# Conditioning groups of a hybrid decoder step issued inside the HGRN output and mLSTM numerator steps

## The chip, the cores and the metric

The kernel runs on one core of one Trainium2 chip. The metric is the device time of one execution in microseconds (us); lower is better. Times of the kernel are medians of runs. The profile and the trace are of one execution, and times in the trace count from the start of its span.

## The reference, cut to what matters

One inference step of a one-layer decoder trunk, for a prompt of 256 tokens and 8 sample sequences of 4 tokens, 288 token columns together, with a model width of 2048:

```python
mod = silu(c) @ ada_w + ada_b                     # 9 condition vectors, 6 x 2048 outputs
sh1, sc1, g1, sh2, sc2, g2 = split(mod, 6)
h = rms_norm(x) * (1 + sc1) + sh1
proj = h @ w_in                                   # 2048 -> 18448
o_hg, S_new = hgrn2_chunked(...)                  # 16 heads
h_ml, C_new, n_new, m_new = mlstm_chunked(...)    # 8 heads
x = x + g1 * (merged @ w_out)
h = rms_norm(x) * (1 + sc2) + sh2
x = x + g2 * conv_ffn(h)
y = rms_norm(x, final_norm_w)
```

`mod`, the conditioning, depends on nothing but `c`, so its product with `ada_w` can be worked off anywhere before its parts are used. Of the operands, all are float32.

## The kernel before

**The stream.** The large products go through TensorE (PE) as a stream of chunks. A chunk is 512 rows by 256 columns of a weight matrix. SyncE (SP) loads it into one of four `raw` buffers (L619), ScalarE (ACT) rounds it to a high part `whi` (L1256), VectorE (DVE) takes the rest as a low part `wlo` (L1689), and PE multiplies the parts with those of the activations: 24 matmuls of 288 columns (L770 to L772). ACT and DVE work three chunks ahead of PE (`LEAD = 3`): ACT starts on chunk n+3 when PE has finished chunk n-1 (L1255), DVE follows ACT (L1688). SP loads chunk n when DVE has finished chunk n-4 (L629). Four chunks make a block in a PSUM bank pair, which ACT evicts.

**The stages.** `w_in` is streamed in nine stages. While PE streams the columns of one group of heads, it works off the recurrent steps of the group before, between the four parts of a chunk. The stages around the change are four of HGRN2 and four of mLSTM. In this text they are called hg1, hg2, hg3 (40 chunks each, HGRN heads 0 to 11 are worked off in them), ml0 (32 chunks, HGRN heads 12 to 15) and ml1, ml2, ml3 (32 chunks, two mLSTM heads each).

**Steps and due times.** Each engine has a written table of the steps of a head and the chunk, counted from the head's turn, in which each is issued (`HG_DUE`, `HG_DUE_PE`, `ML_DUE`, `ML_DUE_PE`, L232 to L235). Turns are at chunks 2, 11, 20, 29 in hg1 to hg3 (`HG_TURNS`), 2, 9, 16, 23 in ml0 (`HG_TURNS_ML`), 0 and 16 in ml1 to ml3 (`ML_TURNS`). On PE a step is issued whole, behind the first quarter of its chunk (`turns`, L809; `chunk`, L777). The steps of one HGRN head that matter here:
- `u` on PE (turn + 3, L1005 to L1017): eight sums of outer products; two of the eight lie in the upper half of the PSUM bank `ab`.
- `state` on DVE (turn + 3, L1916 to L1925): eight dependent operations over these sums, and then a memset that zeroes the upper half of `ab` and counts `u_zero`. In DVE's order it stands behind the low part of chunk n+3 (L1720 to L1722).
- `o` on PE (turn + 5, L1018 to L1039): six full-width matmuls, seven products into 32-partition column groups (L1026), eight into column groups of 8 columns (L1033), and then two full-width ones, `Ks` by `VM` (L1038).
- `ss` on ACT, `y` and `snew` on DVE, `yT` on PE (turn + 5, 6, 6, 7): the normalised output and the new state.

An mLSTM head has, among others, the step `num` (turn + 6, L1079 to L1098), which ends with eight products into column groups (L1095).

**Conditioning groups.** `ada_w` is also cut into chunks of 512 by 256. One such chunk on PE is `ada_chunk` (L792 to L797): four matmuls of the 32 condition columns by 256 weight columns, each into a 32-partition column group of `ab`'s lower half. Four chunks give one block of 256 outputs. Then ACT copies the sums (`ada_rows_of`, L1258), PE transposes them (`ada_turn`, L799 to L804), and DVE sums and adds the bias (`ada_block`, L1707 to L1711). Three blocks go into each stage, as groups of two or four chunks between chunks of the stream.

A string tells the order of each stage, "s" for a stream chunk and "a" for a conditioning chunk: `spread(total, places, group)` puts a group behind each of the given stream chunks (L67 to L71). All engines and SP walk the same string. hg1, hg2, ml1, ml2 and ml3 use fours (`BY_FOUR`), hg3 and ml0 pairs:

```python
HG_KINDS = spread(40, (6, 11, 18, 25, 30, 36), "aa")       # hg3
HG_ML_KINDS = spread(32, (1, 6, 11, 16, 21, 28), "aa")     # ml0
HG_KINDS_4 = spread(40, (11, 24, 36), "aaaa")              # hg1, hg2
ML_KINDS_4 = ("s" * 10 + "aaaa") * 3 + "ss"                # ml1 to ml3: behind chunks 9, 19, 29
```

**What a group waits for.** On PE (L864 to L872) its first chunk of a block waits until DVE has taken the block before, every chunk waits for `u_zero` of the last `u` issued, and for its load. The transposes of a block are issued behind the second stream chunk after its last group, and they too wait for `u_zero` of the last `u` issued:

```python
if k >= 2 and kinds[k - 2] == "a" and before(kinds, k - 1, "a") % 4 == 0:
    turned = a0 + before(kinds, k - 1, "a") // 4
    if sums_made[0]:
        pe.wait_ge(u_zero, sums_made[0] + 1)
    ada_turn(turned - 1, ab)
```

The step `u` in turn waits for ACT's copy and DVE's use of all that was issued before it (L1009, L1010).

**Loads of conditioning chunks.** SP issues them at their place in the string, behind the load of the stream chunk that they follow (L633 to L643). In the stages with pairs there are two buffers, `araw`: a load waits until PE has used the chunk two before it (`a_used`, L637), and all later loads of the stream wait behind it in SP's order. In the stages with fours there are four buffers.

Of the kernel before, what the change touches and what calls it, by code (L numbers as in the profile page):

```python
# [48 lines left out]
FREE = 1  # L49
# [4 lines left out]
KC = 4  # L54
# [16 lines left out]
    return "".join("s" * (b - a) + group for a, b in zip(ends, ends[1:])) + "s" * (total - 1 - ends[-1])  # L71


HG_KINDS = spread(40, (6, 11, 18, 25, 30, 36), "aa")
HG_ML_KINDS = spread(32, (1, 6, 11, 16, 21, 28), "aa")
ML_KINDS = "sssssaa" * 6 + "ss"
UP_KINDS = "s" * 16

# [15 lines left out]
ARING = 2  # L94

BY_FOUR = (1, 2, 5, 6, 7)
HG_KINDS_4 = spread(40, (11, 24, 36), "aaaa")
ML_KINDS_4 = ("s" * 10 + "aaaa") * 3 + "ss"


def a_slot(e):
# [63 lines left out]
UNITS = 8  # L165
# [49 lines left out]
A_HG = 16  # L215
# [44 lines left out]
def build(nc, x_prompt, x_sample, c_prompt, c_sample, state_hgrn, state_mlstm_C, state_mlstm_n, state_mlstm_m,  # L260
# [5 lines left out]
    with ExitStack() as ctx:  # L266
# [478 lines left out]
        def _(pe):  # L745
# [5 lines left out]
            def nothing():  # L751
                return iter(())
# [53 lines left out]
            now = [0]  # L806
            sums_made, turns_made, rows_made = [0], [0], [0]

            def turns(order, step, head, i):  # L809


                for k, j, _, o in order:
                    while now[0] < k:
                        yield
                    drain(step(j, o, head + j, i))
                    yield
# [25 lines left out]
            def stream(N, kinds, a0=None, steps=None, length=4, kt0=0, xparts=None, halves=None, start=False, ahead_of=None):  # L842

                steps = nothing() if steps is None else steps
                for k, kind in enumerate(kinds):
                    if kind == "s":
                        q = before(kinds, k, "s")
                        if ahead_of is not None:
                            ahead_of(q)
                        if start and q < EARLY:  # L850
                            continue
                        now[0] = q
                        b, s = place(q, length, start)
                        if start and q < PARTED:
                            pe.wait_ge(bank_free[q % 2], q // 2 + FREE)
                            chunk(q + 1, q, True, True, q % 2, xh, xl, KC * s, steps, 4 if q == EARLY else None)
                        else:
                            if s == 0:
                                pe.wait_ge(bank_free[b % 2], N[1] + b // 2 + (PARTED // 2 - PARTED // 8) * start + FREE)
                            if xparts is not None and b == 0:  # L860
                                pe.wait_ge(xlo, xparts + s + 1)
                            chunk(N[0] + q + 1, q, s == 0, s == length - 1, b % 2, xh, xl, kt0 + KC * s, steps, halves if q == 0 else None)
                    else:
                        e = before(kinds, k, "a")  # L864
                        if e % 4 == 0:
                            pe.wait_ge(ada_free, UNITS + a0 - A_HG + e // 4 + FREE)
                        if sums_made[0]:
                            pe.wait_ge(u_zero, sums_made[0] + 1)
                        rows_made[0] = a0 - A_HG + (e + 1) // 4
                        g = before_a(a0) + e  # L870
                        pe.wait_ge(mixer_landed(g)[0], mixer_landed(g)[1] + 16 * a_turn(g))
                        ada_chunk(mixer_slot(g), e % 4 == 0, e % 4 == 3, ab, KC * (e % 4)).then_inc(a_used, 1)  # L872
                    if k >= 2 and kinds[k - 2] == "a" and before(kinds, k - 1, "a") % 4 == 0:
                        turned = a0 + before(kinds, k - 1, "a") // 4
                        if sums_made[0]:
                            pe.wait_ge(u_zero, sums_made[0] + 1)
                        ada_turn(turned - 1, ab)
                        turns_made[0] = turned - A_HG
                drain(steps)
# [99 lines left out]
            def hg_step(j, o, n, i):  # L979

                q, k, v = WQ[:, 0, j, :], WQ[:, 1, j, :], WQ[:, 2, j, :]
                if o == "tr":
                    pe.wait_ge(hg["vc"], 4 * i + 1)
                    pe.wait_ge(hg["snew"], n + FREE)
                    for t in range(2):
                        tr(R[:, 1, P * t:P * (t + 1)], v[:, P * t:P * (t + 1)])
                    yield
                    pe.wait_ge(hg["cp"], 2 * (i + 1))
                    for t in range(3):
                        x = mm(R[:, 0, P * t:P * (t + 1)], k[:, P * t:P * (t + 1)], q[:, P * t:P * (t + 1)], start=True, stop=True)  # L990
                        if t == 2:
                            x.then_inc(hg["sc"], 1)
                        if t:
                            yield
                    pe.wait_ge(hg["vc"], 4 * (i + 1))
                    tr(R[:, 1, TP:TPAD], v[:, TP:TPAD]).then_inc(hg["vt"], 1)
                    yield
                if o == "kt":
                    pe.wait_ge(hg["kh"], 7 * (n + 1))
                    pe.wait_ge(hg["out"], n + FREE)  # L1000
                    for t in range(3):
                        x = tr(R[:, 2, P * t:P * (t + 1)], KH[:, P * t:P * (t + 1)])
                    x.then_inc(hg["kt"], 1)
                    yield
                if o == "u":  # L1005
                    pe.wait_ge(hg["tok"], 2 * (n + 1))
                    pe.wait_ge(hg["pt"], n + 1)
                    pe.wait_ge(u_zero, n + 1)
                    pe.wait_ge(ada_rows, UNITS + rows_made[0])  # L1009
                    pe.wait_ge(ada_free, UNITS + turns_made[0] + FREE)  # L1010
                    sums_made[0] = n + 1
                    for c in range(NSUB):
                        r = slice(SUB * (c % 4), SUB * (c % 4 + 1))
                        x = mm(u_of(c), Kt[r, c // 4, :], Vt[r, c // 4, :], start=c % 4 < 3, stop=True, skip_group_check=True)
                        if c % 4 == 3:
                            x.then_inc(hg["u"], 1)
                            yield  # L1017
                if o == "o":  # L1018
                    pe.wait_ge(hg["state"], 8 * (n + 1))
                    for t in range(2):  # L1020
                        mm(R[:, 2, P * t:P * (t + 1)], PT[:, t, :], Vt[:, t, :], start=t == 0, stop=False, skip_group_check=True)
                    yield
                    mm(R[:, 2, TP:TPAD], PT[:, 2, :], Vt[:, 2, :], start=False, stop=False, skip_group_check=True)
                    for c in range(1, NSUB):
                        r = slice(SUB * (c % 4), SUB * (c % 4 + 1))
                        mm(R[r, 2, P * (c // 4):P * (c // 4 + 1)], qs[:, SUB * c:SUB * (c + 1)], Sst[:, c - 1, :], start=False, stop=False, skip_group_check=True)  # L1026
                        if c == 3:
                            yield
                    yield
                    pe.wait_ge(hg["s0"], 16 * (n + 1))  # L1030
                    for r in range(2):
                        for g in range(4):
                            x = mm(R[32 * g:32 * g + 2 * LS, 2, TP:TPAD], Qz[:, g, LS * r:LS * r + 2 * LS], S0[:, 2 * g + r, :], start=False, stop=r == 1, skip_group_check=True)  # L1033
                    x.then_inc(hg["o"], 1)
                    yield
                    pe.wait_ge(hg["vm"], n + 1)
                    for b in range(2):
                        mm(R[:, b, :], Ks[:, :], VM[:, 4 * b:4 * b + 4, :].rearrange("p a b -> p (a b)"), start=True, stop=True).then_inc(hg["us"], 1)  # L1038
                        yield  # L1039
                if o == "yT":  # L1040
                    pe.wait_ge(hg["y"], n + 1)
                    for t in range(3):
                        x = tr(R[:, 2, P * t:P * (t + 1)], Y[:, t, :])
                    x.then_inc(hg["yt"], 1)
                    yield


            def ml_step(j, o, n, i):
# [30 lines left out]
                if o == "num":  # L1079
# [13 lines left out]
                    for r in range(2):  # L1093
                        for g in range(4):
                            x = mm(R[32 * g:32 * g + 2 * LS, 2, 0:MV + 1], mQz[:, g, LS * r:LS * r + 2 * LS], C0[:, 2 * g + r, :], start=False, stop=r == 1, skip_group_check=True)  # L1095
                        if r:
                            x.then_inc(ml["num"], 1)
                        yield  # L1098
                if o == "yT":
                    pe.wait_ge(ml["y"], n + 1)  # L1100
# [1379 lines left out]
```

## Time and profile before

| what | value |
|---|---|
| median of 3 runs (lowest to highest) | 2231.81 us (2231.49 to 2232.9) |
| the profiled execution, its own time | 2232.91 us |
| its span, first to last instruction | 2231.2 us |
| PE busy with matmuls | 2179.2 us, 98% |
| DVE, ACT, POOL busy | 51%, 44%, 16% |
| mean granted TensorE clock | 0.993 |

The profiled execution's own time is 1.7 us more than its span, and 1.1 us above the median of the runs. A row of the timeline gives the start in us, the duration in us, the engine, the line of the kernel, the operation, the tiles and the count; in brackets stands idle time of the engine before it and what ended it. Matmuls overlap, so what an addition to PE costs is read from starts, not from durations.

### The profile page before, as it was taken

The page shows a single profiled execution, that of the slowest core. Times are in us where ns is not written, and L with a number is a line of the kernel's source. Part 1 is how long each engine was busy: PE and PEld are TensorE (multiplying, and loading weights), DVE is VectorE, ACT ScalarE, POOL GpSimd, SP SyncE. Part 2 cuts the span into 40 slices and gives each one's busy share as a digit, 9 for nine tenths or more (in the row PEclk, how much of TensorE's full clock was granted, in tenths as well). Part 3 has the DMA queues.
Part 4 walks back from the last instruction along what each step waited for, and adds up shares of the span by engine and source line. Part 5 has one row for each costly group of instructions (what it writes and reads, how often), then busy time and mean ns, then how long its engine had stood idle before and what let it go on. Part 6 is the DMA issues. An engine that isn't in the chain of part 4 may idle for free. (4 is left out here: it accounts for less than half of the span.)

```text
span 2231.2 us, 42202 instructions
## 1 busy us (share of the span) xinstructions
PE 2179.2 (98%) x17218; PEld 2057.1 (92%) x17218; DVE 1143.9 (51%) x1597; ACT 984.5 (44%) x1365; POOL 362.1 (16%) x525
## 2 busy tenths in 40 slices
PE   6899999999999999999999998999999999999997
PEld 3589999999999999999999987999999999999997
DVE  3356465564565544444445466555555555444443
ACT  3336563564454344454535335434444444433332
POOL 2000322332222331121212240000000000110000
PEclk9999999999999999999999999999999999999999
DMA  9987666666675767668676698555555555555553
GB/s 351 376 283 216 203 197 206 209 199 211 208 226 188 235 190 233 197 211 257 210 222 202 200 311 266 163 167 163 166 167 159 170 161 161 181 161 174 173 168 106
DMA packets 407411, 460.03 MB, mean 206 GB/s; under 512 B 14843, under 2 KB 379955, under 8 KB 406433
## 3 DMA queue, kind: packets, MB, share of 16 engines
q1 hardware_dynamic: 394192, 410.64, 58.8%
q0 software_dynamic: 12240, 46.03, 6.4%
q8 instruction: 109, 1.79, 0.3%
q10 hardware_dynamic: 833, 1.26, 0.2%
q14 instruction: 37, 0.30, 0.0%
HBM read 431.48 MB, written 26.39 MB: 205 GB/s over the span
## 5 line engine op out<-in xcount | busy, mean ns | idle before, releaser
L770 PE MATMUL ps<-xh,whi 128*128 128x288 f32 x3968 | 1190.0, 300 | 14.2 <-issue 7.2
L1689 DVE TENSOR_TENSOR wlo<-raw,whi 128x1024 fp32r<-128x1024 f32 x584 | 739.8, 1267 | 896.9 <-ACT whi L1256 894.8
L772 PE MATMUL ps<-xh,wlo 128*128 128x288 f32 x3968 | 1173.0, 296 | 0.0
L771 PE MATMUL ps<-xl,whi 128*128 128x288 f32 x3968 | 1172.8, 296 | 0.0
L1256 ACT ACTIVATE whi<-raw 128x1024 fp32r<-128x1024 f32 x584 | 616.6, 1057 | 756.3 <-PE ps L772 708.3
L770 PEld LDWEIGHTS ps<-xh,whi 128*128 128x128 f32 x3968 | 747.5, 188 | 54.8 <-issue 40.2
L771 PEld LDWEIGHTS ps<-xl,whi 128*128 128x128 f32 x3968 | 747.5, 188 | 0.7
L772 PEld LDWEIGHTS ps<-xh,wlo 128*128 128x128 f32 x3968 | 747.1, 188 | 0.0
L770 PE MATMUL ps<-ffh,whi 128*128 128x288 f32 x704 | 208.5, 296 | 0.0
L772 PE MATMUL ps<-ffh,wlo 128*128 128x288 f32 x704 | 208.0, 295 | 0.0
L771 PE MATMUL ps<-ffl,whi 128*128 128x288 f32 x704 | 207.9, 295 | 0.0
L770 PEld LDWEIGHTS ps<-ffh,whi 128*128 128x128 f32 x704 | 132.5, 188 | 0.3
L772 PEld LDWEIGHTS ps<-ffh,wlo 128*128 128x128 f32 x704 | 132.2, 188 | 0.0
L771 PEld LDWEIGHTS ps<-ffl,whi 128*128 128x128 f32 x704 | 132.1, 188 | 0.0
L2430 POOL COPY tails<-abuf 128x4 f32 x22 | 4.1, 188 | 419.1 <-ACT abuf L1624 419.1
L2320 POOL TENSOR_TENSOR S<-S,AC 128x1024 f32<-128x1024 f32 x16 | 32.3, 2019 | 133.1 <-PE R L1033 133.1
L2315 POOL TENSOR_TENSOR VM<-Vt,smask 128x1024 fp32r<-128x1024 f32 x16 | 35.4, 2211 | 85.9 <-issue 81.7
L1630 ACT ACTIVATE ffh<-yb 128x576 f32 (+1 forms) x22 | 15.1, 686 | 69.7 <-DVE yb L2110 69.7
L2103 DVE SCALAR_TENSOR_TENSOR acv<-abuf,par,acv 128x304 f32<-128x304 f32 x88 | 41.1, 529 | 0.0
L2425 POOL COPY abuf<-cst 128x16 f32 x44 | 21.2, 513 | 99.6 <-DVE acv L2103 91.0
L1259 ACT ACTIVATE arows<-ab 128x256 f32<-128x256 f32 x26 | 10.0, 383 | 60.2 <-PE ab L796 58.4
L796 PE MATMUL ab<-araw,cs 128*32 128x256 f32 x544 | 36.4, 385 | 0.0
(423 smaller groups left out, 1631.3 us busy)
## 6 DMA issues: line engine op xcount, KB each, us to landing
raw<-in_w_in SPq DMA_DIRECT2D x288, 512.0 KB, 4.7
raw<-in_w_up SPq DMA_DIRECT2D x176, 512.0 KB, 3.6
raw<-in_w_down SPq DMA_DIRECT2D x88, 512.0 KB, 3.5
araw<-in_ada_w SPq DMA_DIRECT2D x74, 512.0 KB, 6.0
uraw_x<-in_ada_w SPq DMA_DIRECT2D x36, 512.0 KB, 10.1
raw<-in_w_out SPq DMA_DIRECT2D x32, 512.0 KB, 3.5
top<-in_ada_w SPq DMA_DIRECT2D x24, 512.0 KB, 8.1
afill<-in_ada_w SPq DMA_DIRECT2D x18, 512.0 KB, 7.4
```

Of the source, the lines that this page charges most:

```text
L770: mm(o, whi[:, s, kk, cols], hi[:, kt0 + kk, :], start=first and kk == 0, stop=False)
L771: mm(o, whi[:, s, kk, cols], lo[:, kt0 + kk, :], start=False, stop=False)
L772: x = mm(o, wlo[:, s, kk, cols], hi[:, kt0 + kk, :], start=False, stop=last and kk == KC - 1)
L796: x = mm(acc[32 * kk:32 * kk + 32, 0:CN], cs[:, kt0 + kk, :], weights[:, kk, :], start=first, stop=last)
L1256: A(whi[:, s], raw[:, s], ACT.Copy).then_inc(hi_done, 1)
L1259: A(arows0[:, :], acc[:, 0:CN], ACT.Copy).then_inc(ada_rows, 1)
L1630: A(ffh[:, bass.ds(2 * i, 2), :], yb[:, :, :], ACT.Copy).then_inc(ff_hi, 1)
L1689: TT(wlo[:, s], raw[:, s], whi[:, s].bitcast(F32), ALU.subtract).then_inc(lo_done, 1)
L2103: STT(acv[:, m, 0:AB - 2], abuf[:, m, w:w + AB - 2], cw[w][:, c1], acv[:, m, 0:AB - 2], ALU.mult, ALU.add).then_inc(ff_conv, 1)
L2315: G(VM[:, :, :], mid(Vt[:, 2, :], NS), rep_last(smask8[:, :, :].rearrange("p a b -> p (a b)"), P), ALU.mult).then_inc(hg["vm"], 1)
L2320: G(S0[:, :, :], S0[:, :, :], rep_last(AC[:, 3, j, :], P), ALU.mult).then_inc(hg["scaled"], 1)
L2425: x = nc.gpsimd.tensor_copy(seq(abuf[:, m, 2 + TP:AB], 2 + LS)[:, :, 0:2], cst[:, bass.ds(2 * i + m, 1), :].rearrange("p o (b j) -> p (o b ...
```

## The change

In each stream on PE, a conditioning group can now be issued before its place in the string is reached. When the stream comes to a stream chunk that is followed by a group, it first leaves a function in the list `inside`. Inside that chunk, the step `o` of an HGRN head calls it behind its column-group matmuls (L1033) and ahead of the two full-width ones, and the step `num` of an mLSTM head calls it behind its column-group matmuls (L1095). The whole group of two or four is then issued there, with the waits that it had. If no such step comes in the chunk, the group is issued behind the chunk, as before. The strings are changed: in hg1 and hg2 the groups follow chunks 16, 25, 34, in hg3 chunks 2, 7, 16, 21, 25, 34, in ml0 chunks 2, 7, 14, 18, 21, 28, in ml1 to ml3 chunks 6, 14, 22. `o` is due in chunks 7, 16, 25, 34 of hg1 to hg3 and 7, 14, 21, 28 of ml0, and `num` in chunks 6 and 22 of ml1 to ml3. So 20 of the 27 groups of these stages are issued inside a step, and seven behind a chunk: those at 2 and 21 in hg3, at 2 and 18 in ml0, and at 14 in each of ml1 to ml3. The code of the other engines and of SP is unchanged; their orders follow the new strings. The number of instructions is the same.

```diff
-HG_KINDS = spread(40, (6, 11, 18, 25, 30, 36), "aa")
-HG_ML_KINDS = spread(32, (1, 6, 11, 16, 21, 28), "aa")
+HG_KINDS = spread(40, (2, 7, 16, 21, 25, 34), "aa")
+HG_ML_KINDS = spread(32, (2, 7, 14, 18, 21, 28), "aa")
...
-HG_KINDS_4 = spread(40, (11, 24, 36), "aaaa")
-ML_KINDS_4 = ("s" * 10 + "aaaa") * 3 + "ss"
+HG_KINDS_4 = spread(40, (16, 25, 34), "aaaa")
+ML_KINDS_4 = spread(32, (6, 14, 22), "aaaa")
...
+            inside = []
+
+            def column_groups():
+                while inside:
+                    inside.pop()()
...
             def stream(N, kinds, a0=None, steps=None, length=4, kt0=0, xparts=None, halves=None, start=False, ahead_of=None):
                 steps = nothing() if steps is None else steps
+
+                def ada(k):
+                    e = before(kinds, k, "a")
+                    if e % 4 == 0:
+                        pe.wait_ge(ada_free, UNITS + a0 - A_HG + e // 4 + FREE)
+                    if sums_made[0]:
+                        pe.wait_ge(u_zero, sums_made[0] + 1)
+                    rows_made[0] = a0 - A_HG + (e + 1) // 4
+                    g = before_a(a0) + e
+                    pe.wait_ge(mixer_landed(g)[0], mixer_landed(g)[1] + 16 * a_turn(g))
+                    ada_chunk(mixer_slot(g), e % 4 == 0, e % 4 == 3, ab, KC * (e % 4)).then_inc(a_used, 1)
+
+                done = [0]
+
+                def group(k):
+                    while done[0] <= k < len(kinds) and kinds[k] == "a":
+                        ada(k)
+                        k += 1
+                        done[0] = k
+
                 for k, kind in enumerate(kinds):
                     if kind == "s":
+                        if kinds[k + 1:k + 2] == "a":
+                            inside.append(lambda k=k: group(k + 1))
                         q = before(kinds, k, "s")
...
                     else:
-                        e = before(kinds, k, "a")
...
+                        column_groups()
...
                             x = mm(R[32 * g:32 * g + 2 * LS, 2, TP:TPAD], Qz[:, g, LS * r:LS * r + 2 * LS], S0[:, 2 * g + r, :], start=False, stop=r == 1, skip_group_check=True)
                     x.then_inc(hg["o"], 1)
+                    column_groups()
                     yield
                     pe.wait_ge(hg["vm"], n + 1)
...
                         if r:
                             x.then_inc(ml["num"], 1)
+                            column_groups()
                         yield
```

## Rows read from the trace of the kernel before

**Rows 1.** The page, busy time of the engines.

```profile
PE 2179.2 (98%) x17218; PEld 2057.1 (92%) x17218; DVE 1143.9 (51%) x1597; ACT 984.5 (44%) x1365; POOL 362.1 (16%) x525
```

**Rows 2.** Timeline of PE: a group of four in hg1, a pair in hg3.

```profile
277.62 0.29 PE L772 MATMUL ps<-xh,wlo 128*128 128x288 f32 x1
277.84 1.07 PE L796 MATMUL ab<-araw,cs 128*32 128x256 f32 x16
...
279.94 0.29 PE L771 MATMUL ps<-xl,whi 128*128 128x288 f32 x1
...
566.15 0.29 PE L772 MATMUL ps<-xh,wlo 128*128 128x288 f32 x1
566.37 1.07 PE L796 MATMUL ab<-araw,cs 128*32 128x256 f32 x16
...
567.61 0.29 PE L771 MATMUL ps<-xl,whi 128*128 128x288 f32 x1
```

**Rows 3.** Timeline of PE: column-group matmuls of an `o` step in ml0.

```profile
782.39 0.53 PE L1026 MATMUL R<-Sst,rstd 128*32 128x128 f32 x11
782.65 0.27 PE L1033 MATMUL R<-S,Qz 128*8 128x128 f32 x1
782.74 0.28 PE L1026 MATMUL R<-Sst,rstd 128*32 128x128 f32 x3
```

**Rows 4.** Waits of PE: us in total, times, longest us.

```profile
PE R L1014 <- DVE mod L1711: 0.6, 4, 0.2
```

**Rows 5.** Waits of SP's queue: us in total, times, longest us.

```profile
SPq L643 <- PE ab L796: 88.2, 16, 11.0
```

**Rows 6.** Timelines of PE, SP, POOL, ACT behind two pairs, in hg3 and ml0.

```profile
686.77 0.40 PE L770 MATMUL ps<-xh,whi 128*128 128x288 f32 x1
...
687.43 2.46 SPq L619 DMA_DIRECT2D raw<-in_w_in  x3
...
693.63 1.06 ACT L1256 ACTIVATE whi<-raw 128x1024 fp32r<-128x1024 f32 x1 [2.24 <-DMA raw<-in_w_in]
...
766.36 0.40 PE L770 MATMUL ps<-xh,whi 128*128 128x288 f32 x1
...
767.31 0.90 POOL L2300 DMA_DIRECT2D S<-in_state_hgrn  x1 [2.73 <-DMA out<-Sst]
...
775.36 1.06 ACT L1256 ACTIVATE whi<-raw 128x1024 fp32r<-128x1024 f32 x1 [3.24 <-DMA raw<-in_w_in]
```

**Rows 7.** Timeline of DVE: the zeroing behind a state step, in ml0 and hg3.

```profile
780.69 0.27 DVE L1925 MEMSET ab<- 128x256 f32 x1
...
636.71 0.27 DVE L1925 MEMSET ab<- 128x256 f32 x1
```

**Rows 8.** Timeline of PE: starts of chunks 22, 23, 24 of hg3, chunk 21 of ml0.

```profile
626.93 0.29 PE L770 MATMUL ps<-xh,whi 128*128 128x288 f32 x1
...
630.12 0.29 PE L770 MATMUL ps<-xh,whi 128*128 128x288 f32 x1
...
634.15 0.29 PE L770 MATMUL ps<-xh,whi 128*128 128x288 f32 x1
...
780.84 0.29 PE L770 MATMUL ps<-xh,whi 128*128 128x288 f32 x1
```

**Rows 9.** Waits of PE, as rows 4: three with long single waits.

```profile
PE ps L770 <- issue: 7.2, 4, 3.4
PE ps L770 <- DVE xl L1756: 5.3, 1, 5.3
...
PE R L749 <- DVE mWQ L1964: 2.4, 2, 1.6
```

**Rows 10.** Stretches behind them: length; PE, PEld, DVE, ACT, POOL busy; clock; DMA; GB/s.

```profile
41.40:48.10 6.70, 3.05 (x13) 3.05 (x14) 5.22 (x5) 5.01 (x7) 0.00 (x0) 0.50 1.04 420
...
1355.50:1362.20 6.70, 5.63 (x23) 5.66 (x24) 5.45 (x6) 6.64 (x12) 0.56 (x1) 0.50 1.12 363
...
1218.10:1224.00 5.90, 5.90 (x46) 5.90 (x47) 3.81 (x7) 2.19 (x5) 0.34 (x1) 1.00 0.55 177
```

More of the change, by code:

```diff
@@ L863, in stream @@
                     else:
-                        e = before(kinds, k, "a")
[L865 to L872, printed above, removed]
+                        column_groups()
                     if k >= 2 and kinds[k - 2] == "a" and before(kinds, k - 1, "a") % 4 == 0:
```

## The prediction

> **What bounds the kernel now.** I read the page first: PE is busy for 98% of the span, and the next engine, DVE, for half of it [rows 1]. So what PE pays at a change of work is paid by the whole, and so is each new gap on PE; time on another engine counts only where PE waits for it. Then the timeline of PE at a conditioning group, for what a group costs beyond its own matmuls; then the waits of SP, the timelines behind two pairs and behind a state step, for what the new places make late; last the longest waits of PE with the clock behind them. All of it is reckoned from starts. A stream chunk takes 626.93 to 630.12, 3.19 us [rows 8], 0.133 us for each of its 24 matmuls.
>
> **Saving 1: the way in and out of a group.** A group of four stands between the matmuls that start at 277.62 and 279.94 [rows 2]: 2.32 us, of which two pitches (0.27) would have passed without it, so it costs 2.05. A pair, from 566.15 to 567.61, costs 1.19. Two more chunks cost 0.86; a group therefore pays 2.05 - 2 x 0.86 = 0.33 however long it is. Behind the column groups of `o` and `num`, PE has come into column groups and must leave them once anyway. What the trace doesn't show is the step from the 8-column products to the 32-column ones of a group. The upper bound of the saving is the whole 0.33; the lower keeps the way in, 277.84 - 277.62 - 0.13 = 0.09 us, and saves 0.24. I take the upper, since the nearest row changes between 32 and 8 columns and back within 0.1 us, in the steady step of such products [rows 3]. 20 of the 27 groups are issued inside: 20 x 0.33 = 6.6 us saved (lower end 4.8). The Trainium skill, page "TensorEngine Tiling (Array Packing)", Key Properties, says that a change of the tiling mode drains TensorE and a change of tile alone does not; by it the saving would be the upper end if both widths are one mode, and the lower if they are two.
>
> **Saving 2.** Four `u` steps wait for DVE's use of a block whose transposes stand one chunk ahead of them, 0.6 us in all [rows 4]. With the new strings no transposes stand in the two chunks ahead of a `u`: 0.6 us saved.
>
> **Cost 1: PE waits for `u_zero` at two transposes.** Pairs have two buffers, so SP holds the load of a pair until PE has used the pair before, and every later load of the stream with it; SP was held by PE's groups for 88.2 us in 16 waits, at no cost to PE [rows 5]. Places of pairs behind the stream were five chunks apart or more. Now two lie nearer, each behind a pair that is issued late, behind its chunk: in hg3 21 and 25, in ml0 18 and 21. In hg3 the load of stream chunk 26 leaves SP only when PE has used the pair behind chunk 21, that is about T, the start of chunk 22. How long that takes stands in rows 6: behind a pair that ended at 686.77 the next load of the stream was issued 0.66 us later, and ACT, which waited for that DMA, started on it at 693.63, T + 6.86. Behind the other pair it was 775.36 - 766.36 = 9.00, with a state load of POOL issued at 767.31 beside it. I take 6.86: POOL loads a head's state a few chunks behind the `o` of the head before, and T is the sixth chunk behind that `o` in hg3 and the fifth in ml0, against the third in the row with 9.00. From ACT's start to the end of the zeroing (high part, low part, state step, memset) it is 775.36 to 780.69 + 0.27 [rows 6, 7], 5.60. In hg3 the low part of chunk 26 stands on DVE ahead of the state step of chunk 23, so `u_zero` comes at T + 12.46. The transposes of the block that ends with the pair behind 21 now fall behind chunk 23, the very chunk of that `u`, and wait for `u_zero`. PE is there after chunks 22 and 23 with one `u`: 626.93 to 634.15, T + 7.22 [rows 8]. It waits 5.24 us. In ml0 T is the start of chunk 19, the held load that of chunk 22, `u` in chunk 19, the transposes behind chunk 20: two chunks, one `u`, the same 5.24. Behind the waiting transposes stands all of PE's stream, so both are paid in full: 10.5 us. `o` waits for the same state step later and finds it done. At DVE the block's sums wait too, but three chunks are split ahead. Ends: with 9.00 each wait is 7.4; without any holding hg3 would still wait 636.98 - 634.15 = 2.8, and ml0 780.96 - 780.84 = 0.1 [rows 7, 8].
>
> **Cost 2: the clock behind these waits.** Behind a single idle time of 5.3 us [rows 9] the granted clock was 0.50 (1.2 of 2.4 GHz), and 13 matmuls took 3.05 us of work [rows 10] where 13 x 0.133 = 1.73 is the full rate: 1.3 us lost. Behind one of 3.4 us it was 23 in 5.63, 2.6 us lost. Behind one of 1.6 us the clock was 1.00. The new waits are nearest to the first: 2 x 1.3 = 2.6 us, at most 5.2, at least 0. The Trainium skill, page "TensorE: Matmul & The Clock Gate", Part 1, counts half of the throttled time as lost; by it the first row would give 1.5, and the sum 0.4 more.
>
> **Costed at nothing.** In `o`, `Ks` by `VM`, and with it `ss` on ACT and `snew` on DVE, comes later by the group, but so does the end of PE's chunk, and `yT` is two chunks on; without that cover each late `yT` would be a wait of tenths. POOL's scaling starts at the products ahead of the group, as before. ACT's copy of the sums finds the group done earlier in its chunk; DVE's sums stay behind the transposes. The loads of a four are issued at most one chunk after the four before is used, into idle buffers; those for ml1 come three chunks earlier than before and may wait for the last HGRN stores, while the stream is loaded several chunks ahead; if that cover went, one wait for a load, about 5 us. The chunk loads behind the pairs at 7 and 18 are late by less than a chunk and have no state step with transposes behind them.
>
> **Sum.** -6.6 - 0.6 + 10.5 + 2.6 = +5.9 us. The profiled execution took 2232.91, so 2238.8 for one like it; it lay 1.1 above the median, and the median becomes 2231.81 + 5.9 = 2237.7. A measurement of this kernel can tell about 0.2%, 4.5 us, from no change.
>
> **The rivals.**
> - *The transposes find `u_zero` done.* The late load decides: if ACT could start on it by T + 1.6 (7.22 - 5.60), there is no wait, and -7.2 leaves 2224.6, faster. For it: SP was held 16 times without PE waiting. Against it: both rows 6 show over 6 us, and no pairs stood so near. Chance 0.12.
> - *The load is no later than before.* Then the transposes of hg3 alone wait, 2.9 with ml0's tenth: -4.3, with half-rate work behind it -3.0: 2227.5 to 2228.8. Chance 0.10.
> - *A state load or store collides with the held load, or a group still pays its way in and out.* 9.00 twice adds 4.3, a longer half rate 2.6: up to 2244.6. No saving at all inside gives 2244.3: the change would then not do what it says; rows 3 speak against it. Chance 0.10.
> - *The clock stays at 2.4 GHz.* 2235.1; against it, rows 9 and 10. Chance 0.06.
>
> **How the numbers follow.** My forecast has the remaining 0.62, with a range of its own of 2234 to 2242 (saving 4.8 to 6.6, half rate 1.3 to 2.6 each, the held load some tenths either way). The range of 2228 to 2244 leaves out the first rival and the upper end of the third. Faster by over 0.2% (below 2227.3): the first rival and a little of the second, 0.15. Within it: the rest of the second, the fourth and the lower edge of the forecast, 0.20. Slower by over 0.2%, above 2236.3: 0.65.
>
> **What the changed profile would show.** The saving: between the column groups of `o` and `Ks` by `VM` a pair fills about 0.86 us and a four 1.7; if it takes 0.1 more each, the way in is paid. The waits: two idle times of about 5 us of PE ahead of transposes of `arows`, ended by DVE's memset at L1925, one behind chunk 23 of hg3 and one behind chunk 20 of ml0; ACT idle for the DMA of the stream just before each; granted clock 0.50 behind each. The `u` steps that waited for L1711 no longer do. If PE has no idle time there, or the idle ends on another engine, cost 1 is wrong, and the time falls under 2228.

## The result and the profile after

| | before | after |
|---|---|---|
| median of the runs, us | 2232.79 (5 runs, 2231.49 to 2232.9) | 2242.84 (5 runs, 2240.56 to 2243.88) |
| ratio | 1 | 1.0046, 95% interval 1.0035 to 1.0057 |
| profiled execution, us | 2232.91 | 2243.88 |
| its span, us | 2231.2 | 2242.1 |

The changed kernel is slower by 10.05 us. 2237.7 was forecast, in a range of 2228 to 2244: the sign and the main cause were right, the size fell 4 to 5 us short (+10.05 against +5.9, 2242.84 against 2237.7). The profiled execution is the longest of the five, 1.0 above their median. One of the eleven executions of the last kernel, e9, took 2802.78 us at a mean granted clock of 0.707, and its ratio leaves it out.

Behind the change, the line numbers of the changed file lie 24 to 26 higher: `u` is L1038, `o` L1045 to L1063, the zeroing L1951, ACT's rounding L1282, DVE's low part L1715, the `mod` operation L1737.

The page's first part, busy time of the engines (after): PE is busy as long as before to 0.2 us [rows 1], in a span that is 10.9 us longer; so new idle time of PE is the first thing to look for.

```profile
PE 2179.4 (97%) x17218; PEld 2064.1 (92%) x17218; DVE 1143.9 (51%) x1597; ACT 984.3 (44%) x1365; POOL 359.7 (16%) x525
```

Waits of PE (us in total, times, longest us), the changed kernel. The first row is new and has the largest total; the `u` steps that waited for DVE's `mod` operation [rows 4] are gone; the last has grown from 2.4 in two [rows 9] to 3.3 in three.

```profile
PE ab L749 <- DVE ab L1951: 10.7, 2, 5.5
...
PE R L749 <- DVE mWQ L1990: 3.3, 3, 1.8
```

The timeline of PE, SP, ACT and DVE at the two long waits, the changed kernel: chunk 22 of hg3 and chunk 19 of ml0 start (T), SP issues the held load of the stream, ACT starts on it, DVE zeroes, PE transposes (in brackets its idle time and what ended it).

```profile
626.71 0.40 PE L770 MATMUL ps<-xh,whi 128*128 128x288 f32 x1
...
627.37 0.51 SPq L619 DMA_DIRECT2D raw<-in_w_in  x1
...
633.74 1.06 ACT L1282 ACTIVATE whi<-raw 128x1024 fp32r<-128x1024 f32 x1 [4.75 <-DMA raw<-in_w_in]
...
639.07 0.27 DVE L1951 MEMSET ab<- 128x256 f32 x1
...
639.39 0.69 PE L749 MATMUL ab<-ident,arows 128*128 128x128 f32 x2 [5.20 <-DVE ab L1951]
...
778.84 0.40 PE L770 MATMUL ps<-xh,whi 128*128 128x288 f32 x1
...
779.50 1.06 SPq L619 DMA_DIRECT2D raw<-in_w_in  x2
...
786.17 1.06 ACT L1282 ACTIVATE whi<-raw 128x1024 fp32r<-128x1024 f32 x1 [6.81 <-DMA raw<-in_w_in]
...
791.50 0.27 DVE L1951 MEMSET ab<- 128x256 f32 x1
...
791.82 0.69 PE L749 MATMUL ab<-ident,arows 128*128 128x128 f32 x2 [5.50 <-DVE ab L1951]
```

ACT starts at T + 7.03 and T + 7.33; the zeroing follows 5.33 later in both (639.07 - 633.74, 791.50 - 786.17).

Stretches of the changed kernel (length; PE, PEld, DVE, ACT, POOL busy; clock; DMA; GB/s): two in each of the waits, with the work behind them, and one in hg1. A granted clock of 0.50 is 1.2 of 2.4 GHz. In hg3 the clock was down for the last 1.2 us of the wait, in ml0 for the last 3.4; behind the wait it stayed down for 5.6 and 3.3.

```profile
633.90:638.10 4.20, 0.30 (x3) 0.06 (x1) 3.09 (x7) 4.17 (x5) 0.00 (x0) 1.00 0.94 274
638.20:639.39 1.19, 0.00 (x0) 0.00 (x0) 0.97 (x3) 1.19 (x2) 0.17 (x2) 0.50 0.83 290
639.39:644.98 5.59, 5.58 (x24) 5.59 (x25) 3.31 (x4) 1.24 (x3) 0.49 (x3) 0.50 0.32 93
...
786.00:788.30 2.30, 0.33 (x3) 0.09 (x1) 1.04 (x1) 2.13 (x3) 0.00 (x0) 1.00 1.10 350
788.40:791.80 3.40, 0.00 (x0) 0.00 (x0) 3.02 (x11) 1.39 (x2) 0.00 (x0) 0.50 0.74 210
791.82:795.16 3.34, 3.34 (x14) 3.11 (x14) 2.51 (x4) 0.00 (x0) 0.00 (x0) 0.50 0.31 68
...
235.40:238.80 3.40, 3.40 (x16) 3.40 (x15) 0.00 (x0) 1.17 (x1) 1.89 (x3) 0.50 0.55 154
```

The timeline of PE at two `o` steps of hg1 in the changed kernel, the first without a group, the second with a group of four inside; the first and last row of each are the stream's matmuls around the step.

```profile
260.66 0.29 PE L772 MATMUL ps<-xh,wlo 128*128 128x288 f32 x1
...
263.13 0.29 PE L770 MATMUL ps<-xh,whi 128*128 128x288 f32 x1
...
294.16 0.30 PE L772 MATMUL ps<-xh,wlo 128*128 128x288 f32 x1
...
295.95 1.04 PE L796 MATMUL ab<-araw,cs 128*32 128x256 f32 x15
296.62 1.24 PE L796 MATMUL ab<-merged,cs 128*32 128x256 f32 x16
297.79 0.73 PE L1063 MATMUL R<-VM,Ks 128*128 128x512 f32 x2
298.36 0.29 PE L770 MATMUL ps<-xh,whi 128*128 128x288 f32 x1
```

The step takes 2.47 us without and 4.20 with the group. The group costs 1.73 inside and cost 2.05 behind a chunk [rows 2]: 0.32 to 0.33 saved.

Where the time went is seen by stage. Each length runs from the first stream matmul of a stage to that of the next, in the profiled execution of each kernel (us); the kernels from e1 on are the experiments of the next section.

| | hg1 | hg2 | hg3 | ml0 | ml1 | ml2 | ml3 |
|---|---|---|---|---|---|---|---|
| before | 153.93 | 154.07 | 155.05 | 129.34 | 125.88 | 125.97 | 125.97 |
| after | 154.23 | 152.82 | 161.61 | 135.52 | 125.32 | 125.59 | 126.21 |
| e1_both_places | 152.71 | 152.83 | 157.09 | 128.86 | 125.32 | 126.30 | 126.21 |
| e2_hg3_place | 152.73 | 152.85 | 157.07 | 135.56 | 125.32 | 126.31 | 125.75 |
| e3_behind_chunks | 153.70 | 153.84 | 162.81 | 138.12 | 125.96 | 126.75 | 126.69 |
| e4_loads_later | 152.72 | 152.85 | 160.88 | 135.17 | 125.33 | 125.33 | 125.33 |
| e5_near_transposes | 154.24 | 152.85 | 158.48 | 136.25 | 125.33 | 125.35 | 125.59 |
| e6_near_pairs | 154.22 | 152.83 | 162.23 | 134.86 | 125.32 | 126.38 | 125.53 |
| e7_filled_wait | 152.72 | 152.83 | 159.11 | 136.35 | 125.33 | 125.33 | 125.33 |
| e8_places_and_loads | 152.71 | 152.83 | 157.55 | 128.82 | 125.33 | 125.33 | 125.33 |
| e9_earlier_transposes | 152.72 | 153.02 | 154.05 | 128.83 | 125.32 | 125.33 | 125.33 |

hg2 shows the saving by itself, 1.25 us for three groups of four and a `u` wait; hg3 and ml0 lose 6.6 and 6.2. ml1 saves 0.56 with its two groups (2 x 0.33 = 0.65 was to be expected); ml2 saves 0.38, and ml3 is 0.24 longer. With the groups inside, hg1 is either 152.7 or 154.2: all eleven profiles have an idle time of 1.43 us at its start, and in three of the ten of changed kernels (after, e5, e6) the clock falls at its end or up to 1.5 us later, and 1.5 us go with it. In the seven others it stays at 1.00 with the same groups in hg1, and nothing that was moved stands ahead of it on PE; but there is one profile of the kernel before, so it is not shown that the clock falls there as often without the change.

### The profile page after: what moved, and what is told of

Read it like the earlier page. It is cut to its first block and busy times, and to the rows that moved or that the text cites. A ratio compares the mean times of both kernels' runs of the same rounds, so it can differ in the third digit from the quotient of the medians.

```text
span 2242.1 us, 42202 instructions
## 1 busy us (share of the span) xinstructions
PE 2179.4 (97%) x17218; PEld 2064.1 (92%) x17218; DVE 1143.9 (51%) x1597; ACT 984.3 (44%) x1365; POOL 359.7 (16%) x525
## 5 line engine op out<-in xcount | busy, mean ns | idle before, releaser
L1715 DVE TENSOR_TENSOR wlo<-raw,whi 128x1024 fp32r<-128x1024 f32 x584 | 737.4, 1264 | 913.0 <-ACT whi L1282 911.2
L1282 ACT ACTIVATE whi<-raw 128x1024 fp32r<-128x1024 f32 x584 | 616.6, 1057 | 760.5 <-PE ps L772 696.4
L1515 ACT ACTIVATE Y<-R 128x128 f32<-128x128 f32 x48 | 12.7, 274 | 52.0 <-PE R L1063 52.0
```

Of the source, the lines that this page charges most:

```text
L1282: A(whi[:, s], raw[:, s], ACT.Copy).then_inc(hi_done, 1)
L1515: A(Y[:, t, :], R[:, 2, P * t:P * (t + 1)], ACT.Square, scale=HSC, accum_out=ss3[:, t:t + 1]).then_inc(hg["ss"], 1)
L1715: TT(wlo[:, s], raw[:, s], whi[:, s].bitcast(F32), ALU.subtract).then_inc(lo_done, 1)
```

## The experiments

**Both places altered.** Theory: the loss is two waits of transposes for the zeroing, with half-rate work behind them. Rival: issuing inside delays the head's own steps wherever it is done.

```diff
-HG_KINDS = spread(40, (2, 7, 16, 21, 25, 34), "aa")
-HG_ML_KINDS = spread(32, (2, 7, 14, 18, 21, 28), "aa")
+HG_KINDS = spread(40, (2, 7, 16, 20, 25, 34), "aa")
+HG_ML_KINDS = spread(32, (2, 7, 11, 16, 21, 28), "aa")
```

> The changed kernel with two strings altered: hg3 has its pairs behind chunks 2, 7, 16, 20, 25, 34 (20 instead of 21), ml0 behind 2, 7, 11, 16, 21, 28 (11 and 16 instead of 14 and 18); all else is as changed. Theory (the loss is the two waits of transposes for the zeroed block, and half-rate work behind them): no pair stands four or fewer chunks behind a pair that is issued late, and transposes come ahead of the next u, so both idle times of PE of 5.2 and 5.5 us and the granted clock of 0.5 behind them are gone. hg3 falls by about 8 us, ml0 by about 7 (one group fewer inside there, 0.33, and a u wait of 0.2 back in each stage): about 2227.7, 5 us under the kernel before, of which 19 groups inside make 6.2 and new small waits in the mLSTM stages take back some 1.5. Rival (issuing inside delays the head's own steps, whatever the places): the waits move to other steps of these stages and the time stays over 2238.

Measured: 2231.05, ratio to before 0.9994 (0.9985 to 1.0003), no difference from before and 3.4 us above what was expected. ml0 went as expected, 128.86, 6.7 us shorter than after. hg3 fell by 4.5 instead of 8. The two long waits are gone, but `u` of chunk 23 waits 1.8 us for the `mod` operation in their place.

**hg3 alone altered.**

```diff
-HG_KINDS = spread(40, (2, 7, 16, 21, 25, 34), "aa")
+HG_KINDS = spread(40, (2, 7, 16, 20, 25, 34), "aa")
```

> Only the string of hg3 altered (pairs behind 2, 7, 16, 20, 25, 34); ml0 as changed. Theory: the wait and the half-rate stretch of hg3 go (5.4 and about 2.6 us, less 0.2 for a u wait that returns), those of ml0 stay at 5.6 and about 1.5: about 2234.9. If the two places were one loss (the second late because of the first), the wait of ml0 would change too.

Measured: 2239.2, ratio 1.0031 (1.002 to 1.0042), 4.3 us above what was expected, 3.3 of it in hg3. ml0 is what it is in after: the two places are two separate losses. The timeline of PE, DVE and POOL in hg3 shows what is late next:

```profile
628.36 0.38 PE L749 MATMUL ab<-ident,arows 128*128 128x128 f32 x2
...
631.31 0.39 PE L1038 MATMUL R<-Vt,lnms 32*128 32x128 f32 x3 [1.78 <-DVE mod L1737]
...
627.67 1.88 DVE L1925 COPY mid<-X 128x32 f32<-128x32 f32 x1
629.59 1.23 DVE L1927 TENSOR_TENSOR X<-X,mid 128x1024 f32<-128x1024 f32 x1
630.73 0.23 DVE L1730 TENSOR_REDUCE msum<-ab 128x18 f32<-128x72 f32 x1
630.99 0.18 DVE L1737 TENSOR_TENSOR mod<-msum,par 128x18 f32<-128x18 f32 x1
...
627.45 2.06 POOL L2341 TENSOR_TENSOR VM<-Vt,smask 128x1024 fp32r<-128x1024 f32 x1 [8.97 <-issue]
```

The transposes are done at 628.5, but DVE's sums stand behind a small copy and a wide operation of the next heads. The copy of 32 columns takes 1.88 us and ends with POOL's operation (629.55 and 629.51). At 201.00 in the kernel before, with no POOL operation beside it, it took 0.19; the difference of 1.69 is nearly the whole wait, though no run takes the collision away by itself. `u` writes the bank that DVE still has to read, so PE waits. In this stretch behind the wait the granted clock was 0.64:

```profile
631.30:635.90 4.60, 4.59 (x34) 4.48 (x35) 3.91 (x10) 3.21 (x4) 0.66 (x3) 0.64 0.64 191
```

**Places kept, all groups behind their chunks.**

```diff
                     x.then_inc(hg["o"], 1)
-                    column_groups()
...
                             x.then_inc(ml["num"], 1)
-                            column_groups()
```

> The changed kernel with the places kept, but every group issued behind its chunk, as before (the two calls in the output step and the numerator removed). Theory: each of the 20 groups pays its way in and out again, 20 x 0.327 = 6.5 us, and nothing else moves: both waits stay at 5.4 and 5.6 within a few tenths, time about 2249.3. Rival (the group inside is what makes the loads and the zeroed block late): the waits shrink and the time falls under 2243.

Measured: 2250.27, ratio 1.008 (1.0065 to 1.0096): 7.4 us above after in the medians, 6.9 in the spans, against 6.5. The price is cleanest where nothing else differs: hg2 is 1.02 longer for its three groups, ml1 0.64 for its two, 0.32 to 0.34 each. (In hg1 the half rate of after's profile hides it; in ml0 a new wait of 1.3 us for DVE's `merged` stands beside it.) The waits for the zeroing are 10.4 us in two. Being inside is worth what was priced and has no visible part in these waits; the places have.

**The first loads of ml1 to ml3 at their old place.**

```diff
+ML_LOADS_4 = spread(32, (9, 14, 22), "aaaa")
...
-                stage(ml_base(i), ml_kinds(i), win_v, ml_cols(i), A_ML + 3 * i)
+                stage(ml_base(i), ML_LOADS_4 if i else ml_kinds(i), win_v, ml_cols(i), A_ML + 3 * i)
```

> The changed kernel, but in ml1, ml2 and ml3 SP issues the four loads of the first group three chunks later, at their old place behind the load of chunk 9; PE uses them at the same place. Theory (the small waits ahead of the value transposes of ml2 and ml3, 0.26 and 0.88 us, come from these loads standing beside the stores of the state, so that the next state load leaves POOL later and meets DVE's casts): the stores land in about 5 us instead of 9 to 10, DVE's cast of 3.25 us in ml3 is back under 1 us, both waits go, about 1.1 us less than the changed kernel, 2241.7. Rival (they come from the group inside the numerator, or from the phase of the stage): both waits stay. A wait of PE for the loads themselves would show that three chunks are too late.

Measured: 2241.09, ratio 1.0039 (1.0023 to 1.0054). ml2 and ml3 are both 125.33, as ml1: 0.26 and 0.88 us gone. The timeline of SP, POOL, DVE and PE in ml3, first the changed kernel:

```profile
1088.20 1.06 SPq L643 DMA_DIRECT2D araw<-in_ada_w  x2
1089.37 1.38 SPq L643 DMA_DIRECT2D top<-in_ada_w  x2
...
1089.48 0.94 POOL L2393 DMA_DIRECT2D out<-C  x1 [17.21 <-DVE C L2029]
...
1101.17 0.92 POOL L2372 DMA_DIRECT2D C<-in_state_mlstm_C  x1 [5.31 <-DMA out<-Cp]
...
1102.26 2.67 POOL L2368 TENSOR_TENSOR mWG<-mSG 128x1152 f32<-128x1152 f32 x1
...
1101.73 3.25 DVE L1987 CAST mWQ<-kw 128x32 fp32r<-128x32 f32 x1
...
1105.44 0.96 PE L749 MATMUL R<-ident,mWQ 128*128 128x128 f32 x7 [0.68 <-DVE mWQ L1990]
```

and the kernel with the later loads:

```profile
1086.92 0.94 POOL L2394 DMA_DIRECT2D out<-C  x1 [17.22 <-DVE C L2030]
...
1093.80 0.92 POOL L2373 DMA_DIRECT2D C<-in_state_mlstm_C  x1 [0.48 <-issue]
...
1094.88 2.68 POOL L2369 TENSOR_TENSOR mWG<-mSG 128x1152 f32<-128x1152 f32 x1
...
1099.48 0.18 DVE L1988 CAST mWQ<-kw 128x32 fp32r<-128x32 f32 x1
```

From the store of the state to the next state load it is 11.7 us in the one and 6.9 in the other: beside the four conditioning loads the two stores land 9.2 and 9.9 us after their issue instead of 5.4 and 5.1, POOL waits for them (5.31 us), and the operation behind its load slides onto DVE's cast. The cast ends at 1104.98, POOL's operation at 1104.93. The mechanism expected named POOL's load; the operation behind the load is what the cast ends with. The cast begins 0.53 us ahead of that operation, while POOL still issues the load (1101.17 to 1102.09), so the load may have a part too.

The phase of the stages decides how much of this reaches PE, as the rival had it in part. In ml2 and ml3 of every kernel with the early loads this cast is drawn out, to between 1.99 and 3.42 us; with the later loads (e4, e8, e9) it is 0.18 in both stages of all three. PE loses only what lies above some 2.4 us: with casts of 1.99 and 2.27 both stages of e7 take 125.33 us, with 3.42 ml2 of e6 takes 126.38.

**Collision kept, held load removed.** The next two take the two parts of a wait apart, in hg3.

```diff
-HG_KINDS = spread(40, (2, 7, 16, 21, 25, 34), "aa")
+HG_KINDS = spread(40, (2, 7, 16, 21, 27, 34), "aa")
```

> Read in hg3 alone. Pairs behind 2, 7, 16, 21, 27, 34: the pair behind 25 goes to 27, so that no load is held behind the pair at 21, while the transposes stay behind chunk 23, the chunk of a u. Theory (two parts: the transposes stand in the chunk of that u, 2.8 us, and the held load makes the zeroing 2.5 us later): the wait falls from 5.4 to about 2.8 us and does not go. If the held load is all of it, the wait goes; if the place of the transposes is all of it, it stays at 5.4. The pair at 27 is behind its chunk and pays 0.33 again.

Measured: 2239.02 in one run. In hg3 the wait is 2.77 us, the size expected, so the place beside the `u` is one half of it and the held load the other:

```profile
636.78 0.69 PE L749 MATMUL ab<-ident,arows 128*128 128x128 f32 x2 [2.77 <-DVE ab L1951]
```

**Held load kept, transposes ahead of the `u`.**

```diff
-HG_KINDS = spread(40, (2, 7, 16, 21, 25, 34), "aa")
+HG_KINDS = spread(40, (2, 7, 16, 20, 24, 34), "aa")
```

> Read in hg3 alone. Pairs behind 2, 7, 16, 20, 24, 34: two pairs four chunks apart, so a load is held behind the pair at 20 as in the changed kernel, but the transposes come behind chunk 22, ahead of the u of chunk 23. Theory: ACT waits for the held load as before, the zeroing is late, and PE waits for nothing, since no transposes stand behind it: hg3 is 8 us shorter than in the changed kernel, less 0.5 for one pair behind its chunk and a u wait. If a held load stops PE by itself (the stream, or the output step), a wait of some us is left.

Measured: 2243.44 in one run, hg3 162.23, longer than in after. The expectation failed. The timeline of SP, ACT, DVE and PE:

```profile
625.73 13.93 SPq L619 DMA_DIRECT2D raw<-in_w_in  x6
...
632.41 1.06 ACT L1282 ACTIVATE whi<-raw 128x1024 fp32r<-128x1024 f32 x1 [7.10 <-DMA raw<-in_w_in]
...
633.50 1.23 DVE L1715 TENSOR_TENSOR wlo<-raw,whi 128x1024 fp32r<-128x1024 f32 x1 [4.74 <-ACT whi L1282]
634.64 1.88 DVE L1925 COPY mid<-X 128x32 f32<-128x32 f32 x1
...
637.95 0.18 DVE L1737 TENSOR_TENSOR mod<-msum,par 128x18 f32<-128x18 f32 x1
...
638.28 0.59 PE L1038 MATMUL R<-Vt,lnms 32*128 32x128 f32 x3 [6.46 <-DVE mod L1737]
```

The held load is that of chunk 25, which PE starts only at 647.37; what PE waits for is the block's `mod` operation, which stands in DVE's order behind the low part of that chunk. Of the 6.46 us, some 1.7 are again the copy beside POOL's operation, which stood from 634.42 to 636.47. A held load thus stops PE through whatever stands behind it on DVE: the zeroing in after, the sums here.

**The wait of hg3 filled with matmuls.**

```diff
+                        if a0 == A_HG + 9 and before(kinds, k + 1, "s") == 24:
+                            pe.wait_ge(bank_free[0], N[1] + 3 + FREE)
+                            for _ in range(41):
+                                mm(ps[:, 0, 0, 0:T], xh[:, 0, 0:P], xh[:, 0, 0:T], start=True, stop=True)
                         if sums_made[0]:
                             pe.wait_ge(u_zero, sums_made[0] + 1)
                         ada_turn(turned - 1, ab)
```

> The changed kernel, but in hg3 41 matmuls of 288 columns whose results are written over by the next chunk stand ahead of the two late transposes, so that PE works through the wait (41 x 0.133 = 5.5 us). Theory: the transposes start when they did, the granted clock stays at 1.0 behind them, and chunk 24 takes 3.2 instead of 5.6 us: hg3 is 2.4 to 2.9 us shorter, 2240.2. If the lower clock is not the idle time's doing, chunk 24 still takes over 5 us; if the filling is too long, the transposes start later by that.

Measured: 2239.96, ratio 1.0034 (1.002 to 1.0047). hg3 is 159.11, 2.50 us shorter than in after, with 41 matmuls more, which take 5.40 us from start to start of the transposes. The timeline of PE:

```profile
632.46 5.56 PE L902 MATMUL ps<-xh 128*128 128x288 f32 x41
637.86 0.38 PE L749 MATMUL ab<-ident,arows 128*128 128x128 f32 x2
```

and the stretch behind it (columns as above), at a granted clock of 1.00:

```profile
638.00:642.00 4.00, 4.00 (x33) 4.00 (x32) 3.30 (x4) 1.15 (x2) 0.09 (x1) 1.00 0.22 50
```

So the wait costs its own length, and its idleness 2.5 us more by the clock.

**Both places and the later loads.** The edits of e1 and e4 together.

> Both altered strings (hg3 with 20, ml0 with 11 and 16) and the later loads in ml1 to ml3 together. Theory: the sum of the two, about 2226.6, 6 us under the kernel before; the upper end of the saving (19 x 0.327 = 6.2 and two u waits of 0.2) is then reached but for 0.4 us in the first head of hg3 and ml0. Rival: if the place alone is worth less than 10 us, or the loads at their old place make PE wait, 2228 to 2230.

Measured: 2230.65, ratio 0.9989 (0.998 to 0.9998), 4.0 us above what was expected. ml0 to ml3 are as expected; hg3 has the `u` wait of e1 again, 2.3 us here.

**Transposes three chunks ahead of the `u`.** What was left told what to do: give DVE time for the sums. The kernel is that of the experiment before, and the edit stands against it.

```diff
-HG_KINDS = spread(40, (2, 7, 16, 20, 25, 34), "aa")
+HG_KINDS = spread(40, (2, 7, 13, 18, 25, 34), "aa")
```

> As the kernel with both strings and the later loads, but hg3 with its pairs behind 2, 7, 13, 18, 25, 34: the transposes of the middle block stand behind chunk 20, three chunks ahead of the u of chunk 23 instead of one, at the price of one group fewer inside (three of six). Theory (what was left in hg3 is the wait of that u for DVE's use of the transposed block, which DVE does late, and half-rate work behind it): no wait of u for that, granted clock 1.0 through the stage, hg3 about 1.0 us shorter than in the kernel before (3 x 0.327, less 0.2 of the first head, plus a u wait gone), 3.5 us shorter than with 20: about 2227.2. Rival (a late load behind the pairs at 13 and 18 makes a new wait): hg3 stays over 156 us.

Measured: median 2227.74, ratio 0.998 (0.9971 to 0.9989), against 2232.28 of the kernel before beside it: 4.5 us faster than before, and 15 faster than the change. 2227.2 was expected. hg3 is 154.05, 1.00 shorter than before, as expected, and its clock stayed at 1.00:

```profile
540.00:693.00 153.00, 153.00 (x1332) 146.36 (x1331) 88.26 (x117) 79.62 (x120) 44.14 (x57) 1.00 0.67 209
```

DVE has the block's `mod` operation done at 623.6, 4.8 us ahead of the copy that meets POOL, and `u` finds it done:

```profile
623.44 0.18 DVE L1738 TENSOR_TENSOR mod<-msum,par 128x18 f32<-128x18 f32 x1
...
628.38 1.88 DVE L1926 COPY mid<-X 128x32 f32<-128x32 f32 x1
```

## Why the prediction was right, and what it under-priced

| step | forecast, us | measured in the profiled execution, us |
|---|---|---|
| groups inside | -6.6 | -6.5 (20 x 0.32 to 0.33) |
| `u` waits gone | -0.6 | -0.9 (4 x 0.22) |
| waits for the zeroing | +10.5 | +11.0 |
| half rate behind them | +2.6 | +4.1 |
| costed at nothing | 0 | +1.8 |
| clock in hg1 | not in the sum | +1.5, in three of ten profiles |

The measured rows add up to 11.0; the seven stages of the table together are 11.1 longer than before. The median, 2242.84, lies in the stated range but above the 2234 to 2242 that the prediction gave its own forecast: the range was wide enough for terms that it did not have, and one of them, the clock in hg1, came by chance in this profile.

**Saving 1** was right at its upper end: the group inside takes 1.73 us, and four chunks at 0.43 make 1.72, so nothing is left for a step from 8 to 32 columns. The Trainium skill, page "TensorEngine Tiling (Array Packing)", Key Properties, says that a change of the tiling mode drains TensorE and a change of the tile alone does not; the trace agrees if products of 8 and of 32 columns count as one mode, which the page does not say.

**Saving 2**: such a `u` step takes 0.22 us longer from start to start, not the 0.15 of idle time that the waits show.

**Cost 1** was right in place, mechanism and nearly in size. PE stood 5.36 us longer than a pitch at 639.39 (from a last matmul at 633.90) and 5.65 at 791.82 (from 786.04), against 5.24 each. ACT started 0.2 and 0.5 later than the 6.86 taken from [rows 6], and the chain behind it was 5.33 + 0.27 long, the 5.60 of the sum. The bound without holding, 2.8 in hg3, is what e5 measured, 2.77. The rival by which the transposes would find the zeroing done fell at once; that in which the load comes no later fell with the held starts.

**Cost 2 is the term that was mis-sized.** It priced half rate from the stretch with 13 matmuls [rows 10] because that idle time was the nearest in length. In hg3 half rate lasted through nearly the whole of chunk 24: 22 matmuls with 0.24 us between them instead of 0.133, 2.4 us, and the transposes; e7, which takes only the idleness away, gives 2.50. In ml0 it was 1.6: the stage is 6.66 longer than in e1, which has one group fewer inside (0.33) and a `u` wait (0.22), and 5.65 of these 7.21 is the wait. Together they are 4.1 instead of 2.6. The idle times of the two are 0.3 us apart, but in hg3 the clock fell 1.2 us before the end of the wait, in ml0 3.4 us before it. For hg3 the other row of the same group, 23 matmuls and 2.6 us lost, was the better one; the length of the idle time ahead does not tell how long the half rate lasts behind it.

**"Costed at nothing" was the step that failed outright.** The text looked at whether the earlier conditioning loads of ml1 to ml3 would find buffers, and took the stream's lead as cover. The cover did hold: PE never waited for a load there. But the loads went out beside the state's stores, the state load behind those stores left POOL later, and POOL's next operation fell onto DVE's cast: 1.1 us in ml2 and ml3, which e4 gives back. The remaining 0.7 us, 0.2 in hg3 and 0.5 in ml0, is what the other rows leave over. Part of it is seen ahead of `yT` of their first heads, which starts 0.27 and 0.28 us behind the last matmul instead of 0.13 (577.35, 738.97); the rest is not explained, and no experiment took it apart.

**A cover that does not hold.** "At DVE the block's sums wait too, but three chunks are split ahead" was true of after, where nothing followed that needs the sums soon. e6 and e2 show that it is no cover in itself: with a `u` one chunk behind the transposes, PE waits for these sums, 6.46 us behind a held load and 1.78 without one.

## What to carry to other kernels

A saving on the busiest engine is worth its price times its count, and can be read to a few hundredths from one timeline; what decides such a change is where the moved pieces now stand in every other engine's order. For each moved step, list what is queued behind its load on the loading engine, what stands behind that on the converting engine, and which step of the busiest engine needs that; then give each such pair a distance in chunks. Here four places in two strings, moved by two or three chunks, and one load order turned 10 us lost into 4.5 gained, with the same work.

## What the runs showed of the hardware

- **DVE can stand still beside POOL.** Two small DVE operations with all operands in SBUF ended as POOL's two-operand operation did: a copy of 32 columns took 1.88 us beside POOL's 2.06 in e2, a cast of 32 columns 3.25 beside POOL's 2.67 in ml3 of after, and 0.18 without it in e4. The Trainium skill, page "SBUF — State Buffer", section "SBUF: two separate sides", says that for some DVE operations, those in a two-port mode or with two SBUF inputs, the two engines share a pair of ports which the one that starts first holds for a whole instruction while the other is blocked; the trace agrees, the two ends lying 0.04 and 0.05 us apart. Such a wait is not shown as one: it lengthens the busy time of DVE.
- **The clock can fall behind a short idle time.** Behind 1.43 us at the start of hg1 it fell to 0.50 in three profiles of eleven and not in the others. Behind 1.8 to 1.9 us ahead of value transposes in the stage after ml3 it fell in three of ten (e3, e4, e9). Behind 1.78 us in e1 and e2 and 2.26 in e8 it fell each time (0.60 to 0.65 over the next 4 us), and so it did behind 2.77 us in e5 and behind each of the waits of 4.75 to 6.46 us in hg3 and ml0. The prediction had only one row at 1.00 behind 1.6 us to go by.
- **Half rate costs less than half.** For these matmuls of 288 columns the pitch is 0.24 us at 1.2 GHz and 0.133 at 2.4, so 0.107 us of 0.24 are lost for each, 0.45 of the time at the lower clock.
